# Halo products of the first feed-forward in blocks of eight k tiles instead of four

### Which function is being tuned?

```python
def _swiglu(h, wg, wu, wd):
    return (jax.nn.silu(h @ wg) * (h @ wu)) @ wd

def reference(x, ...):
    for layer in range(DEPTH):
        i = layer // 2
        h = _rmsnorm(x, g_mix[layer])
        if layer % 2 == 0:
            ...  # gMLP and chunk attention, output projection
        else:
            x = x + _conv_module(h, c_w1[i], c_b1[i], c_dw[i], c_bdw[i],
                                 c_ln_g[i], c_ln_b[i], c_w2[i], c_b2[i])
        h = _rmsnorm(x, g_ffn[layer])
        x = x + _swiglu(h, f_wg[layer], f_wu[layer], f_wd[layer])
    return _rmsnorm(x, g_final)
```

### Which lines change?

The constant of the block length goes from 4 to 8. In the up stage one halo block of eight units is left for each group, behind k = 7; in the down stage the blocks come behind k = 7, 15 and 21, of eight, eight and six units. The transposes behind k = 3 stay, now with no halo block ahead of them. A ring slot of the first feed-forward is released by the longer block. Products, loads and their order among themselves are the same.

```diff
-HALO_BLOCK = 4
+HALO_BLOCK = 8
```

### What does the profiler show before the change?

How to read it: one execution, slowest core, us unless ns; L and a number is a source line. 1 busy time by engine, 2 the same in 40 slices (tenths; PEclk the granted TensorE clock), 3 DMA queues, 4 the chain that set the end, 5 groups by cost and what they waited for, 6 DMA issues and landing times.

```text
span 456.9 us, 7880 instructions; the slowest of 8 cores (454.3 to 456.9 us)
## 1 busy us (share of the span) xinstructions
PE 444.1 (97%) x3134; PEld 367.5 (80%) x3134; DVE 318.9 (70%) x549; ACT 273.1 (60%) x423; POOL 2.1 (0%) x11
## 2 busy tenths in 40 slices
PE   8899999999989999999999999999999999999994
PEld 8899888888868977767678676899995778889883
DVE  2858566044562896876869762689986889988982
ACT  3941250223357667766567560759876898878962
POOL 1000000000000000000000000000000000000000
PEclk9899999999999999999999999999999999999999
DMA  7999994052200866787269999867424999999941
GB/s 184 329 279 318 304 332 151 1 184 93 93 0 1 276 243 232 279 273 265 94 226 294 346 300 357 290 261 245 137 83 153 300 337 339 339 346 342 345 169 46
DMA packets 20068, 104.96 MB, mean 230 GB/s; under 512 B 2496, under 2 KB 5440, under 8 KB 8896
## 3 DMA queue, kind: packets, MB, share of 16 engines
q1 hardware_dynamic: 19888, 104.45, 68.4%
q10 hardware_dynamic: 144, 0.00, 0.0%
HBM read 103.93 MB, written 0.52 MB: 229 GB/s over the span
## 4 chain that ended last, share of the span: by engine, by line
PE 92%; DVE 2%; DMA 2%; ACT 1%; issue 1%; SPq 0%; ACTq 0%; DVEq 0%
PE ps L682 14%; PE ps L686 13%; PE ps L683 13%; PE ps L531 8%; PE ps L827 8%; PE ps L710 7%; PE ps L484 7%; PE ps L647 4%; DMA wring<-in_w_mix 2%; PE ps L856 2%; PE ps L628 2%; PE ps L547 2%; PE ps L927 2%; PE ps L561 1%; PE ps L695 1%
## 5 line engine op out<-in xcount | busy, mean ns | idle before, releaser
L1427 DVE TENSOR_TENSOR w_lo<-wring,w_hi 128x1024 fp32r<-128x1024 f32 (+1 forms) x144 | 162.7, 1162 | 33.4 <-ACT w_hi L1043 31.1
L1043 ACT ACTIVATE w_hi<-wring 128x1024 fp32r<-128x1024 f32 (+1 forms) x144 | 142.1, 1016 | 54.2 <-PE ps L686 51.5
L682 PE MATMUL ps<-w_hi,h_hi 128*128 128x512 f32 (+1 forms) x188 | 71.7, 381 | 0.0
L686 PE MATMUL ps<-w_hi,h_lo 128*128 128x512 f32 (+1 forms) x188 | 69.9, 372 | 0.0
L683 PE MATMUL ps<-w_lo,h_hi 128*128 128x512 f32 (+1 forms) x188 | 69.8, 371 | 0.0
L682 PEld LDWEIGHTS ps<-w_hi,h_hi 128*128 128x128 f32 x188 | 35.4, 188 | 8.5 <-issue 2.5
L686 PEld LDWEIGHTS ps<-w_hi,h_lo 128*128 128x128 f32 x188 | 35.4, 188 | 6.3
L683 PEld LDWEIGHTS ps<-w_lo,h_hi 128*128 128x128 f32 x188 | 35.4, 189 | 5.7
L682 PE MATMUL ps<-w_hi,a_hi 128*128 128x512 f32 x88 | 35.6, 405 | 0.0
L686 PE MATMUL ps<-w_hi,a_lo 128*128 128x512 f32 x88 | 34.7, 395 | 0.0
L683 PE MATMUL ps<-w_lo,a_hi 128*128 128x512 f32 x88 | 34.7, 394 | 0.0
(11 more groups left out here) (242 smaller groups left out, 711.0 us busy)
## 6 DMA issues: line engine op xcount, KB each, us to landing
wring<-in_w_up SPq DMA_DIRECT2D x40, 1024.0 KB, 8.2
wring<-in_w_dn SPq DMA_DIRECT2D x22, 1024.0 KB, 12.1
wring<-in_w_mix SPq DMA_DIRECT2D x13, 1024.0 KB, 15.7
wring<-in_w_conv SPq DMA_DIRECT2D x8, 1024.0 KB, 9.8
wring<-in_w_up_last SPq DMA_DIRECT2D x8, 512.0 KB, 8.3
wring<-in_w_proj SPq DMA_DIRECT2D x4, 1024.0 KB, 4.8
x_raw<-in_x_band SPq DMA_DIRECT2D x8, 352.0 KB, 9.5
bias<-in_near SPq DMA_DIRECT2D x1, 1024.0 KB, 17.3
```

The costliest lines, as they stand in the source:

```text
L682: pe.matmul(into, x_hi, w_hi[:, buf, cols], start=start, stop=False)
L686: return pe.matmul(into, x_lo, w_hi[:, buf, cols], start=False, stop=stop)
L1043: se.activation(w_hi[:, buf, 0:words], unit_in(j), ACT.Copy).then_inc(hi_ready, 1)
L1427: ve.tensor_tensor(w_lo[:, buf, 0:words], unit_in(j), w_hi[:, buf, 0:words].bitcast(F32), ALU.subtract).then_inc(lo_ready, 1)
```

### How fast was the old version?

| | us |
|---|---|
| median of 3 runs | 459.23 (458.09 to 459.48) |
| the profiled execution | 458.72 |
| its span, slowest core (core 0) | 456.9 |
| TensorE busy | 444.1 (97%) |
| VectorE busy | 318.9 (70%) |
| ScalarE busy | 273.1 (60%) |
| halo products in up and down, L710 | 560 instructions from 162.5 to 286.1 us of the span |
| chain that ended last | PE 92%, DVE 2%, DMA 2% |

### Did it help?

New time over old: 1.0093, so slower.

The changed kernel takes 463.0 us (median of 4 runs, 462.81 to 463.4), beside 459.36 us of the kernel before on the same chip (4 runs, 458.09 to 459.58): a ratio of 1.0093, 95% interval 1.0075 to 1.0111. It is slower, and no run of it is in the range that was predicted. The profiled execution took 463.18 us. In two of the kernels of the experiments (g4_short and g4_down4) one execution each was slow, with some cores at a lower granted clock (495.06 and 479.64 us); the ratios leave these out, and without them the two medians would be 458.62 and 456.87 us.

What follows compares the result with a forecast made beforehand. The prediction took TensorE to bound the kernel where the change acts; merging 18 halo blocks into nine would save 3 x 0.34 + 6 x 0.14 = 1.9 us, with late loads just holding, giving 457.2 us, range 455.6 to 459.6.

Steps and rivals of the forecast that it cites:

- TensorE is the bound: From 156.8 to about 286 us TensorE is busy 14.00 of every 14 us at full granted clock.
- fewer block starts save about 1.9 us of it: Up and down stages: 18 halo blocks become nine, saving 3 x 0.34 + 6 x 0.14 = 1.9 us on TensorE's path.
- The down loads just hold: Start of the down stage: first four down loads, issued together at about 235 us, should just arrive in time.
- the fourth down load: Tightest place: lands near 249 us at 325 to 350 GB/s, split by 251.5, wanted at about 252.7.
- the ring's slack: Up stage: loads issued some 7.6 us later still fit, 4 MB in about 15.7 us, 267 GB/s, below 325.
- still ahead of their pairs: Convolution loads come up to 7 us later, but still before the pairs that need them.
- the gain reach the end: Behind the feed-forward the order is the same, so the gain should last to the kernel's end.
- The strongest way to be slower: Down loads, late and in bursts, miss TensorE's need at two or three blocks, 1 to 2 us each: about 461 us.

Runs made afterwards that it cites:

- g4_short: The changed kernel with group 4 of the up stage alone back in two halo blocks of four: 458.67 us, ratio 0.9998.
- g4_down4: The changed kernel with halo blocks of four in group 4 and in the down stage, five merges left: 456.94 us, ratio 0.9956.

### Why was the prediction wrong?

The main cause of the measured outcome (463.0 us, 0.93% slower) is that the first two loads of the down stage's weights are asked for some 7 us later, because the ring slots they reuse are held until the end of group 4's longer halo block. Delaying those loads alone (by 8.4 us on core 7), in a kernel otherwise as before, gave 465.02 us (ratio 1.0131); the changed kernel with only group 4's halo block split again, and so these loads early, gave 458.67 us (ratio 0.9998). Nothing else had to be changed to get the loss, and with this one of the nine merges undone it was gone.

Point by point:

- **TensorE is the bound, and fewer block starts save about 1.9 us of it: right, and the size was a little low.** An eight-unit block took 3.59 us against 3.72 for two of four. From the first up product to the first down product, its wait aside, core 6 took 1.6 us less than before (2.5 us later with a wait of 4.1 us in between). The down stage took 44.0 us instead of 44.9 on core 0 of the kernel with group 4 split again. Added up over these two kernels, that makes an estimate of 2.5 us for all nine merges, not 1.9: I had counted only 0.14 us for a block with transposes behind it, but each of groups 1 to 3 got 0.27 us shorter (15.65 us from block to block instead of 15.92), as the transposes take less time on the chain behind split products (0.44 us) than behind a halo block (0.59 us). The Trainium skill, "TensorEngine Tiling (Array Packing)", Key Properties, says that changing the tiling mode drains the engine; the trace agrees, as the 256-column halo products with 32 stationary columns are such a change, and each block costs about 0.14 us beyond its products and another 0.20 us at the first product behind it.
- **The down loads just hold: wrong, and this is the step that failed.** The prediction took a load as needed when TensorE multiplies its unit, and so looked at the fourth down load (forecast to land near 249 us; ScalarE's wait for it ended at 250.7 on core 6, 17.1 us after the first was issued and not 14). But ScalarE splits units ahead of TensorE, in one queue with the activations. There the second load was wanted at 241.1 us (ScalarE had split both units of the first by then), ahead of the activations of group 4 that TensorE needs for its first down product. It landed at 244.4, 10.8 us after the first was issued at 233.63. TensorE stood idle for 4.1 us on that core, and for 2.5 to 5.1 us on all eight. I had treated the ring's slack as a matter of bandwidth over a block (4 MB in 15.7 us); the last up group has half-size units and lasts only 8.7 us (233.5 to 242.2), so down loads asked for at the end of group 4 have almost no time.
- **It isn't the order on ScalarE alone.** With group 4's activations moved ahead of the waiting split, the kernel took 464.28 us: core 6's wait before the down stage vanished and one of 2.9 us for the activations of group 5 came instead.
- **Not foreseen: the idle time can cost clock as well.** On core 6, behind 4.1 us of idle time, the granted clock of 247 to 251 us was 0.50, the 1.2 GHz level, and the first twelve down products took 5.20 us instead of 2.89, a loss of 2.3 us. On core 0 the wait was 2.5 us, the clock stayed at 1.00, and the span was 455.3 us, within the 454.3 to 456.9 us of the cores before. The length of the wait alone doesn't decide it: in the kernel before with its slots held as in the changed one, core 5 waited only 1.8 us and its first twelve down products took 4.42 us, while core 0 waited 2.2 us and they took 2.87. So most of the loss on the slow cores is one wait and the half-speed products behind it. The Trainium skill, "TensorE: Matmul & The Clock Gate", What's actually happening, has the array's clock gated by how busy the engine has lately been, with two levels of 1.2 and 2.4 GHz; the trace agrees, with 0.50 behind the wait and 1.00 from 252 us on.
- **Conv loads "still ahead of their pairs": true, but one load behind them was not.** With the down stage in blocks of eight, the last seven convolution loads are issued late (on core 6 from 279.4 us on instead of 267.5) and in two bursts, and the first projection load queues behind them. On core 6 ScalarE waited 2.2 us for it (0 before) with the convolution's copies behind it in its queue, and TensorE then 1.6 us. Over the stages, core 6 was 2.5 us late at the first down product, 3.9 us at the convolution, 5.2 us at the projection and 5.7 us at the end. The prediction had the gain reach the end; this wait took part of it. With the first down loads early again, this second wait ate most of the saving: cores with it started the projection 191.4 us after the first up product, a core without it 189.9, and the kernel tied. With the down stage's blocks at four as well, and so five merges left, the wait was gone and the kernel took 456.94 us, ratio 0.9956.
- **"The strongest way to be slower" was this one, with too little weight.** It named late down loads costing 1 to 2 us each at two or three blocks, for about 461 us, and the chance of slower was put at 0.11. The real shape was one wait of up to 5.1 us at one place, with a clock loss behind it.

### What carries over to other kernels?

When buffers are released in larger portions, don't compare only bandwidth with the average need: find the shortest stretch between a release and the first engine that waits for the new data, and take that engine's place in its own queue, with everything that stands behind it. Look first at the joints between stages, where units change size or the next stage's first data is fetched; a coarser release can be kept elsewhere and left out there, as here, where eight-unit blocks in five of the six up groups gave 0.44%, and the same in group 4, the last but one, cost more than that. Moving the consumer's work around the late data didn't help; asking earlier did.

### What did the runs show of the hardware?

- A wait of TensorE of 2.5 us (core 0) left the granted clock at 1.00; after one of 4.1 us (core 6) twelve products of 512 columns started 0.43 us apart instead of 0.23, until 251.5 us, 5.2 us after work resumed. Short waits went both ways: of 1.8 us (core 5) and 2.2 us (core 0) in the kernel before with its slots held as in the changed one, the first brought products 0.43 us apart and the second none. All waits of 3.1 us and more at this place, in these two kernels, brought some.
- Four 1 MB loads asked for together reached ScalarE one after the other: on core 6 ScalarE's waits for the first four down loads ended at 239.1, 244.4, 247.6 and 250.7 us, the first 5.5 us and the second 10.8 us after the first was issued. The same loads left core 0 with 2.5 us of idle time and core 2 with 5.1 us, though all cores run the same program; what sets which core is served first stays open.
- On the chain four transposes took 0.59 us behind a halo block and 0.44 us behind split products, so part of what looked like the transposes' own time belongs to the halo block ahead of them. That it is the change from the halo's tile shape is an inference that no run tested.
